# Second feed-forward of a two-layer decoder: GpSimd splits only the first weight panel ahead of the end of the output projection, the others behind VectorE's last low part

**Trace summary.** The page is one execution under the profiler, slowest core; times in us unless marked ns, Lnnn a source line. Parts: engine busy times, 40 slices in busy tenths (PEclk is TensorE's granted clock), DMA queues, the critical chain, the costliest instruction groups (busy, mean ns, idle before and its releaser), DMA issues.

```text
span 2742.9 us, 42436 instructions
## 1 busy us (share of the span) xinstructions
PE 2617.5 (95%) x16925; PEld 2443.0 (89%) x16925; DVE 1131.1 (41%) x2070; ACT 605.3 (22%) x1308; POOL 804.7 (29%) x433
## 2 busy tenths in 40 slices
PE   8999479999999999999999998998989999999998
PEld 8999466899999999999777777777989999999998
DVE  4446642522222222254645435457662222223224
ACT  3003541200110011021233333452221011101113
POOL 1005500333333333323000001334643333333330
PEclk9999789999999999999999999999999999999999
DMA  3124201211111111111000002883211111111111
GB/s 96 47 70 145 82 25 39 69 47 47 46 46 46 46 46 46 46 46 35 20 20 20 19 0 75 276 280 101 58 58 47 47 46 46 46 46 46 46 31 62
DMA packets 191165, 168.60 MB, mean 61 GB/s; under 512 B 16036, under 2 KB 180134, under 8 KB 186829
## 3 DMA queue, kind: packets, MB, share of 16 engines
q1 hardware_dynamic: 172926, 115.33, 14.3%
q0 software_dynamic: 7584, 41.98, 4.4%
q10 hardware_dynamic: 10551, 9.83, 1.1%
HBM read 157.97 MB, written 9.36 MB: 61 GB/s over the span
## 4 chain that ended last, share of the span: by engine, by line
PE 87%; DVE 7%; issue 2%; ACT 2%; PEld 1%; DMA 1%; DVEq 0%; ACTq 0%; PEldq 0%; SPq 0%
PE psum L1997 26%; PE psum L2013 26%; PE psum L509 9%; PE psum L1835 8%; PE psum L2037 3%; PE psum L2200 3%; PE psum L2163 2%; PE psum L2290 2%; PE psum L2212 1%; PE psum L2235 1%; DVE M L1626 1%; PE psum L2153 1%; DVE Zr L432 1%; DVE G L1422 1%; DVE M L440 1%
## 5 line engine op out<-in xcount | busy, mean ns | idle before, releaser
L1513 DVE TENSOR_TENSOR X<-psum,X 128x344 f32<-128x344 f32 x384 | 197.7, 516 | 472.6 <-PE psum L2013 472.6
L1997 PE MATMUL psum<-Gr,Mr 128*128 128x344 f32 x1536 | 368.7, 322 | 8.9 <-DVE Zr L432 8.9
L2013 PE MATMUL psum<-Zr 128*128 128x344 f32 x2304 | 365.9, 320 | 1.2 <-DVE X L1513 1.2
L2013 PE MATMUL psum<-Zr,Mr 128*128 128x344 f32 x2304 | 365.7, 320 | 0.0
L1997 PE MATMUL psum<-Gr,Zr 128*128 128x344 f32 x1536 | 365.4, 320 | 0.0
L2013 PEld LDWEIGHTS psum<-Zr 128*128 128x128 f32 x2304 | 363.4, 188 | 1.5 <-DVE X L1513 1.5
L2013 PEld LDWEIGHTS psum<-Zr,Mr 128*128 128x128 f32 x2304 | 363.5, 188 | 0.0
L1037 ACT ACTIVATE Zr<-M 128x344 fp32r<-128x344 f32 x192 | 94.4, 492 | 1180.1 <-DVE M L1501 1180.1
L777 POOL TENSOR_TENSOR Mr<-W,ones 128x1024 fp32r<-128x1024 f32 x72 | 138.4, 1922 | 586.1 <-PE psum L1997 216.9
L777 POOL TENSOR_TENSOR Zr<-W,ones 128x1024 fp32r<-128x1024 f32 x75 | 144.3, 1925 | 516.5 <-PE psum L2013 232.9
L1997 PEld LDWEIGHTS psum<-Gr,Mr 128*128 128x128 f32 x1536 | 267.6, 189 | 9.8 <-DVE Zr L432 9.5
(11 more groups left out here) (366 smaller groups left out, 3564.7 us busy)
## 6 DMA issues: line engine op xcount, KB each, us to landing
W<-in_w_up SPq DMA_DIRECT2D x64, 512.0 KB, 4.1
W<-in_w_down SPq DMA_DIRECT2D x64, 512.0 KB, 3.5
W<-in_w_in SPq DMA_DIRECT2D x26, 512.0 KB, 4.0
W<-in_w_out SPq DMA_DIRECT2D x20, 512.0 KB, 4.1
Z<-in_x_prompt SPq DMA_DIRECT2D x8, 512.0 KB, 6.6
M<-kq_scratch ACTq DMA_DIRECT2D x8, 512.0 KB, 4.6
out_y_p<-Z SPq DMA_DIRECT2D x8, 512.0 KB
M<-decay_scratch SPq DMA_DIRECT2D x6, 512.0 KB, 3.8
```

What stands on the lines that cost most here:

```text
L1513: dve.tensor_tensor(x[:, m, blk(b)], bank[v % DBANKS][:, 0:TB], x[:, m, blk(b)], ALU.add)\
L1997: mm = pe.matmul(bank[v % DBANKS][:, 0:TB], w[:, k, :], r[:, k, blk(b)], start=(k == 0 and c == 0), stop=(k == KD - 1 and c == 2))
L2013: mm = pe.matmul(bank[v % DBANKS][:, 0:TB], w[:, k, :], r[:, k, blk(b)], start=(k == 0 and c == 0), stop=(k == KH - 1 and c == 2))
```

**Old kernel.**

- time, median of 3 runs: 2746.64 us (2744.07 to 2746.75)
- profiled execution, its own time: 2744.74 us
- span of that execution: 2742.9 us
- TensorE matmul busy: 2617.5 us (95%)
- VectorE / ScalarE / GpSimd busy: 1131.1 / 605.3 / 804.7 us
- chain that ended last, TensorE's share: 87%
- GpSimd high part of a panel (L777), mean: 1.92 us
- GpSimd low part of a panel (L779), mean: 2.52 us
- last output-projection matmuls, first up matmul of the second feed-forward: at 1986.5 us, at 1986.61 us

**Reference program.**

```
y = heads @ p['w_out1']                      # output projection of the attention
x = x + y
h = rmsnorm(x, p['norm_ffn'][layer])         # x * rsqrt(mean(x*x) + EPS) * g
a = jax.nn.relu(h @ w_up)                    # 1024 -> 4096
x = x + (a * a) @ w_down                     # 4096 -> 1024
```

**Patch.** GpSimd walks the panels of a chunk in order. In the first chunk of layer 1 each of the first four panels waits for one more of the last four units of the output projection, which frees its buffer. The change adds to panel 1 a wait for VectorE's last low part (number 15 of the 16). Panels 2 and 3 come behind panel 1 on the same queue. Panel 0 is as it was. No work is added or removed, and the first feed-forward is untouched.

```diff
@@ -799,6 +799,8 @@
                             pool.wait_ge(sem("dense_mm"), U_OUT0 + KD * NB)
                         if layer == 1:
                             pool.wait_ge(sem("dense_mm"), U_OUT1 + (NB - 1) * KD + KD // 2 + j + 1)
+                        if layer == 1 and j == 1:
+                            pool.wait_ge(sem("fin_gl"), low_ready(2, ORDER1[-1], NB - 1))
                     if j >= SPLITS:
                         pool.wait_ge(sem("mlp_mm"), i * (UP + DN) + (layer * U_MLP + panel_units(j - SPLITS)))
                     elif not isinstance(i, int):
```

**Predicted.** TensorE bounds nearly everywhere but here waits for VectorE; 10.2 us won (7.8 earlier low part, some 2 slower matmuls gone), up to 1 us perhaps lost, gave 2736.7 us, range 2734.0 to 2741.0.

**Effect.** The kernel needs nearly the same time, 0.43% less.

The changed kernel takes 2734.89 us, median of 8 runs (2730.18 to 2740.50), against 2746.69 us for the kernel before on the same chip (8 runs, 2742.03 to 2752.52). The ratio is 0.9957 with a 95% interval of 0.9945 to 0.9968, so the gain is between 8.8 and 15.1 us. The profiled execution took 2734.94 us with a span of 2733.1 us, 9.8 us under the 2742.9 us of before.

A forecast was written before the change was run, and what follows sets the result against it.

The forecast's parts named there:

- TensorE is held by VectorE here, and VectorE by GpSimd's splits: At the first up unit TensorE waits 2.49 and 6.45 us for VectorE, whose SBUF-only operations take turns with GpSimd's splits.
- Low part 7 is ready 4.8 us after the first up matmul: On VectorE from 1986.88, 4.5 us of work up to low part 7, ready near 1991.4 instead of 1999.2.
- The slower matmuls go with the long stall, worth some 2 us: On TensorE before the sums of squares, some 2 of 10.2 us are slower matmuls after the long stall, expected to go.
- Panel 1, split behind the last low part, just fits: At up unit 3, panel 1 is needed at 2000.9, its split ends near 2000.6; up to 1 us may be lost.
- TensorE bounds the rest, so the gain reaches the end: After the sums of squares, TensorE bounds all that follows, so the 10.2 us gain there should reach the end.
- The strongest way to the other side: At the first up evictions, late splits collide, hold four PSUM banks and stall TensorE over 10 us, giving about 2750 us.

**Why the prediction was right.**

The main cause: VectorE's sums of squares and low parts (the small rests of the rounded activations, numbered 0 to 15) between the last projection units and low part 15 no longer share their time with GpSimd's splits of weight panels 1 to 3. TensorE waited 8.94 us for low parts 6 and 7 of the norm's output and then ran at half its clock; now it waits 0.76 us and keeps its clock. Measured from the first up matmul, the sums of squares come 10.63 us earlier (8.56 us instead of 19.19), 8.18 us from the stalls and 2.45 us from faster matmuls, and at the first down eviction, behind the 12 up units and one down unit, 10.62 us of it are still there.

1. *TensorE is held by VectorE here, and VectorE by GpSimd's splits.* Right. With six extra GpSimd operations of a split's kind put into the quiet time, and the splits left late, VectorE's 344-wide sums took 2.20 us again instead of 0.50, and the whole gain was gone (2745.75 against 2746.72 us). With eight GpSimd fills in the same place, which write the same buffer and read nothing, the sums took 0.51 us and the gain stayed (2737.17 us, ratio 0.9959). A writing operation as long as a split's was not run. The page "SBUF — State Buffer" of the Trainium skill says in its section "Who interferes with whom" that VectorE and GpSimd share a pair of SBUF ports, taken for a whole instruction, and that a VectorE operation with two SBUF inputs is blocked by a GpSimd operation that reads SBUF, and not by one that only writes it. By that rule the fills and the evictions from PSUM would not be slowed, and the traces agree: 0.51 us for a sum beside a fill, 0.50 us for an eviction beside a split.

2. *Low part 7 is ready 4.8 us after the first up matmul.* Right, and 0.6 us sooner: TensorE went on with it 4.22 us after its first up matmul (1991.65 - 1987.43). The sums and evictions had been priced at 0.5 us and a 688-wide low part at 1 us; from start to start they took 0.42 to 0.43 us and 0.85 us.

3. *The slower matmuls go with the long stall, worth some 2 us.* Right: 2.45 us in all, 2.19 of them in the 27 matmuls behind the long stall (6.53 us before, 4.34 us now). The granted clock was 0.50 for about 5 us behind the stall of 6.45 us and is 1.00 in the same place now. With panels 0 and 1 split early and only 2 and 3 late, stalls of 2.51 and 1.39 us were enough for a clock of 0.54 in the next 3.4 us, worth 1.67 us. The stall of 0.76 us cost no clock. The weight loads that ran beside the slow matmuls are not the reason: with the six extra operations the clock was 0.50 behind the stall too, with a DMA share of 0.00.

4. *Panel 1, split behind the last low part, just fits.* Right. Its split ran from 1996.09 to 2000.46. Up unit 3 (counted from 0), the first that needs panel 1, started at 2001.50; the margin is 1.0 us, where the prediction's sums left 0.3 us and allowed a loss of up to 1 us, and the trace shows no wait there. Before, panel 1 was ready 4.7 us after the first up matmul; now it is ready 13.0 us after it and needed at 14.1. The change spends nearly all of this slack and not more.

5. *TensorE bounds the rest, so the gain reaches the end.* Right: the spans of the traces differ by 9.8 us, which is the 10.62 us of the stage less the 0.82 us by which it began later in the trace after. The medians differ by 11.8 us where 10 us were forecast, and the interval (8.8 to 15.1 us) holds the 10.6 us of the stage. What of the 11.8 us lies above 10.6 us was not traced to anything; it is within the spread of the runs.

6. *The strongest way to the other side, that the late splits hold up the first up evictions and fill the four PSUM banks, did not happen.* The collisions are there: the first subtraction that makes a low part of a hidden unit took 1.54 us beside a split of panel 2, where it takes 0.52 us alone. But TensorE did not wait for it.

What the prediction did not weigh is how narrow the place of the wait is. Releasing panel 1 behind low part 7 instead of 15 cut the same two stalls to the same 0.76 us in all and gained nothing (2748.76 us, ratio 1.0005), as the wait moved to the last sum (8.96 us). With the wait at panel 2, so that panel 1 is split early too, about half of the gain was left (ratio 0.9978). With the wait at panel 0 nothing was gained (ratio 1.0000), as TensorE waited 10.68 us for that panel.

**What to carry to other kernels.**

Where VectorE works on operands in SBUF on the path to TensorE, look at what GpSimd does in that stretch, even if it is work that TensorE needs soon: here 15 us of splits done early cost 10.6 us, and the same splits done 9 us later cost nothing, because TensorE had work from panel 0 until then. The order is: what TensorE needs first, then the other engine's whole chain up to the last result, and only then the rest, with the deadline of each piece worked out from TensorE's units. Count a stall of several microseconds as more than its length, since the matmuls behind it can be slower (here 8.18 us of stalls took 2.45 us of slower matmuls with them).

**What the runs showed of the hardware.**

- The delay is by whole operations and not by a share of bandwidth: beside a split a 344-wide sum took 2.20 us instead of 0.50 and a 688-wide low part 2.64 us instead of 0.92, the same 1.7 us more for either width. From 1986.18 to 1996.32 in the kernel before, four such VectorE operations and four split operations went in turn. Of these the high part took 2.53 us beside VectorE and 1.90 us alone, the low part up to 2.55 us and 2.34 to 2.40 us.
- GpSimd fills of 128x1024 fp32 took 1.0 us each (8.04 us for eight) beside VectorE's two-input operations, and VectorE showed no loss. No fill was timed alone.
- TensorE's 344-column matmuls started every 0.157 us at a granted clock of 1.00 (48 in 7.55 us) and every 0.287 us at 0.50 (12 in 3.44 us, behind the long stall of the kernel before). The page "TensorE: Matmul & The Clock Gate" of the Trainium skill, in its section "Wait — 56ns, not 53.3ns?", gives columns over 1.2 GHz for the lower level and columns over 2.4 GHz plus 2.5 ns for the upper one, an estimate of 0.287 and 0.146 us; the trace agrees on the first and shows 8% more on the second, and the measurement decides.
